# Reordering priorities in the first third of a diffusion-transformer layer on eight cores

## What was changed

Five edits:
- the value products get 10.5 in place of 9, so that scores (10) go first
- normalizing a late tile gets 18 in place of 20, the eviction of its transposes 11 in place of 19, and the head chains of pair 0 get 20 in place of 18
- the rope of pair 0 gets 20 (keys) or 21 (queries) in place of 23
- the rope's first product, `zn * cos`, goes to VectorE or GpSimd, whichever the model has free sooner
- the gate blocks no longer wait as a whole for the end of attention of pair 2: in each block of columns tiles 4 to 11 go first, and only tiles 0 to 3 wait

```diff
+    PO, RP, CH, NX, EG = True, 20, 20, 18, 11
...
-            ends.append(S.spawn(out(j, k2, op), 19))
+            ends.append(S.spawn(out(j, k2, op), EG))
...
-            yield S.spawn(rope(kr[kj], kind, t0 - 4, rb if early else None), 23)
+            yield S.spawn(rope(kr[kj], kind, t0 - 4, rb if early else None), 23 if p else RP + (1 if kind == 'q' else 0))
...
-                    bview(ct[:, ti, :], ((64, 2), (0, 4), (1, 64))), ALU.mult)]
+                    bview(ct[:, ti, :], ((64, 2), (0, 4), (1, 64))), ALU.mult, eng="any" if PO else "dve")]
...
-        chains[p].append(S.spawn(g, 18 if p == 0 else 22))
+        chains[p].append(S.spawn(g, CH if p == 0 else 22))
...
-        av_end = S.spawn(av(), 9)
+        av_end = S.spawn(av(), 10.5)
...
+    GORD = [(nb, t0) for nb in range(2) for t0 in (4, 6, 8, 10, 0, 2)]
+    GORD += [(nb, t0) for nb in range(2, 4) for t0 in (4, 6, 8, 10, 0, 2)]
...
-        yield [proj_end[3], att_end[2]]
+        yield proj_end[3]
...
-        for nb in range(4):
+        last = {nb: max(i for i, x in enumerate(GORD) if x[0] == nb) for nb in range(4)}
+        for n, (nb, t0) in enumerate(GORD):
             yield wev[4, nb]
             w = wslot[4, nb]
-            for t0 in range(0, 12, 2):
-                j = yield banks
...
+            if t0 < 4:
+                yield att_end[2]
+            j = yield banks
...
+            if n == last[nb]:
+                op.then(lambda w=w: w_free.give(w))
...
-        S.spawn(norm_x(tt), 20)
+        S.spawn(norm_x(tt), NX)
```

More of the change, by code:

```diff
@@ L1312, in gates @@
         ends = []
-        for nb in range(4):
+        last = {nb: max(i for i, x in enumerate(GORD) if x[0] == nb) for nb in range(4)}
+        for n, (nb, t0) in enumerate(GORD):
             yield wev[4, nb]
             w = wslot[4, nb]
-            for t0 in range(0, 12, 2):
-                j = yield banks
[L1318 to L1322, removed]
+            if t0 < 4:
+                yield att_end[2]
+            j = yield banks
+            for i in range(2):
+                for k0 in range(0, 16, 4):
+                    op = S.mm([(bank(j)[:, i * 256:(i + 1) * 256], hts(kc, t0 + i), wring[w][:, kc, :], kc == 0, kc == 15) for kc in range(k0, k0 + 4)])
+            ends.append(S.spawn(out(j, t0, nb, op), 24))
+            if n == last[nb]:
+                op.then(lambda w=w: w_free.give(w))
         yield op
```

## The program it belongs to

```python
def attention_and_gates(y, cvec):                 # one layer, D = 2048
    sh1, sc1, g1, sh2, sc2, g2 = adaln(cvec, w_ada, b_ada)
    h = rms_norm(y, norm1_w) * (1 + sc1) + sh1
    q, k, v, u, g = project_mixers(h, w_in)       # q, k: RMS norm by head of 64
    q, k = rope(q), rope(k)                       # latent tokens only
    a = softmax(q1 k1' / 8) - lam * softmax(q2 k2' / 8)      # 8 heads, two maps
    att = rms_norm(a @ v, subln_w) * (1 - lam_init)
    sgu = gelu(u) * (w_s @ layer_norm(gelu(g)) + b_s)        # chunks of 128
    y = y + g1 * (concat(att, sgu) @ w_o)
    h = rms_norm(y, norm2_w) * (1 + sc2) + sh2
    return y + g2 * (square(relu(h @ w1)) @ w2)
```

## Baseline

| quantity | us |
|---|---|
| time, median of 3 | 2481.0 (2478.48 to 2489.12) |
| profiled execution, its own time | 2477.29 |
| its span, slowest core | 2476.3 |
| spans of the eight cores | 2466.2 to 2476.3 |
| TensorE busy | 2362.5 (95%) |
| VectorE busy | 1077.1 (43%) |
| ScalarE busy | 716.7 (29%) |
| GpSimd busy | 202.2 (8%) |

### Profiler output for the unedited kernel

One profiled execution on the slowest core, in us unless ns is written; L12 is line 12 of the kernel. 1 busy time (PEld: TensorE's weight loads), 2 busy tenths in 40 slices (PEclk: granted clock), 3 DMA queues, 4 the chain that ended last, 5 costly groups with the idle time before them and its releaser, 6 DMA issues.

```text
span 2476.3 us, 38379 instructions; the slowest of 8 cores (2466.2 to 2476.3 us)
## 1 busy us (share of the span) xinstructions
PE 2362.5 (95%) x16224; PEld 1365.7 (55%) x16224; DVE 1077.1 (43%) x2150; ACT 716.7 (29%) x1166; POOL 202.2 (8%) x372
## 2 busy tenths in 40 slices
PE   2577999999999999999999999999999999999999
PEld 2357888888788854444444444444444444444444
DVE  2147672754742236454201231332524626528347
ACT  3047665665655553222232001001011010010110
POOL 2101112111101022000110000000000000000000
PEclk7578999999999999999999999999999999999999
DMA  9998786886625167976572222222332423424346
GB/s 207 175 203 169 99 119 104 108 117 109 97 40 91 24 105 140 255 213 133 93 122 52 51 52 51 51 51 51 83 69 57 89 57 69 83 50 80 68 94 189
DMA packets 168728, 252.09 MB, mean 102 GB/s; under 512 B 101104, under 2 KB 106864, under 8 KB 154480
## 3 DMA queue, kind: packets, MB, share of 16 engines
q0 software_dynamic: 54240, 164.94, 39.0%
q1 hardware_dynamic: 114320, 84.69, 14.6%
HBM read 348.80 MB, written 32.67 MB: 154 GB/s over the span
## 4 chain that ended last, share of the span: by engine, by line
PE 90%; DMA 7%; DVE 1%; ACT 1%; another core or an unknown queue 1%; issue 0%; POOL 0%; SPq 0%; DVEq 0%; ACTq 0%; POOLq 0%
PE ps L452 89%; DMA ada<-wa 3%; DMA gpart<-modl 1%; DMA hT<-xm 1%; DMA gp<-gpart 1%; DMA xt<-xs 1%; DMA sv<-t 1%; PE ps L462 0%; DVE hT L514 0%; DVE xn L514 0%; DVE hO L514 0%; ACT hT L485 0%; POOL ada L573 0%; ACT xn L485 0%
## 5 line engine op out<-in xcount | busy, mean ns | idle before, releaser
L452 PE MATMUL ps<-hT,wf 128*128 128x512 bf16 x3072 | 665.0, 379 | 0.0
L452 PE MATMUL ps<-wf,aT 128*128 128x512 bf16 x3072 | 665.0, 379 | 0.0
L452 PEld LDWEIGHTS ps<-wf,aT 128*128 128x128 bf16 x3072 | 300.4, 98 | 362.2 <-issue 0.8
L452 PEld LDWEIGHTS ps<-hT,wf 128*128 128x128 bf16 x3072 | 300.2, 98 | 362.5 <-issue 0.8
L485 ACT ACTIVATE tm<-ps 128x512 f32<-128x512 f32 x192 | 114.2, 597 | 1029.4 <-PE ps L452 1029.4
L452 PE MATMUL ps<-wr,hT 128*128 128x256 bf16 x3072 | 373.2, 278 | 6.6 <-DVE hT L514 6.1
L507 DVE TENSOR_TENSOR aT<-tm 128x512 bf16<-128x512 f32 x192 | 132.7, 692 | 548.2 <-ACT tm L485 545.4
L485 ACT ACTIVATE P<-ps 128x1024 bf16<-128x1024 f32 x304 | 295.3, 1020 | 197.4 <-PE ps L452 197.0
L452 PEld LDWEIGHTS ps<-wr,hT 128*128 128x128 bf16 x3072 | 295.0, 100 | 70.8 <-issue 33.9
L507 DVE TENSOR_TENSOR acc<-acc,ps 128x512 f32<-128x512 f32 x216 | 148.4, 687 | 157.6 <-PE ps L452 156.9
L452 PE MATMUL ps<-VV,P 128*128 128x129 bf16 x2432 | 164.2, 219 | 1.9 <-DVE gst L507 1.9
(11 more groups left out here) (139 smaller groups left out, 1484.7 us busy)
## 6 DMA issues: line engine op xcount, KB each, us to landing
wf<-wf POOLq DMA_DIRECT2D x64, 1024.0 KB, 8.3
wr<-wa POOLq DMA_DIRECT2D x96, 256.0 KB, 7.0
ada<-wa POOLq DMA_DIRECT2D x32, 512.0 KB, 43.7
xt<-xs POOLq DMA_DIRECT2D x14, 1024.0 KB, 11.3
wr<-wqkv POOLq DMA_DIRECT2D x48, 256.0 KB, 11.2
x1d<-xw SPq DMA_DIRECT2D x12, 1024.0 KB, 5.6
x1b<-x1d SPq DMA_DIRECT2D x48, 256.0 KB, 4.0
wo<-wo POOLq DMA_DIRECT2D x32, 256.0 KB, 12.0
```

Source lines behind the costliest of these rows:

```text
L452: ins = e.matmul(o, lhsT=l, rhs=r, start=st, stop=sp, skip_group_check=True)
```

## On the chip

The edit hardly moved the run time (-0.41%).

| quantity | before | after |
|---|---|---|
| time, median, us | 2481.0 | 2472.4 |
| ratio, 95% interval | | 0.9959 (0.9941 to 0.9977) |
| profiled execution, span of the slowest core, us | 2476.3 | 2468.6 |
| span of core 0, us | 2476.3 | 2464.9 |
| TensorE busy (slowest core) | 2362.5 | 2360.8 |

What follows compares the result with a forecast made beforehand. The prediction took TensorE to bound the kernel from about 265 us on, so that only earlier late tiles could shorten it. Its terms, 6 + 1 - 1 = 6 us saved, gave 2475 us, range 2464 to 2486.

Steps and rivals of the forecast that it cites:

- The sum: Whole kernel: 6 us from buffer turns, 1 us from the clock, minus 1 us for GpSimd's rope product; 6 us saved.
- quicker turns of the x buffers: Late tiles, 165 to 265 us: 1 us saved on each of 6 buffer turns, 6 us of the 16.6 idle.
- the clock: TensorE from 165 to 265 us, clock down to 0.66 in two slices: the slower clock returns about 1 us.
- the rope product on GpSimd: Rope product takes 1.26 us on GpSimd against 0.69 on VectorE and delays GpSimd's issues: minus 1 us.
- Scores first and gate blocks: Attention with its fillers, TensorE already busy: these edits only swap one filler for another and buy nothing.
- The way to the other side: GpSimd products and longer-held banks: longer late stretch, some ten 2 us waits at 600-700 us; 2500 us; over 0.5% slower 0.07.

## Afterwards

### Why the prediction was right, and which steps of it were not

The forecast was 2475 us, with a range of 2464 to 2486 and 0.71 on a change within 0.5%. The kernel took 2472.4 us, 0.41% less.

**The main cause.** The late x tiles are normalized and evicted ahead of the head chains of pair 0. The last x tile is asked for at 210.9 us in place of 220.2, TensorE's idle time from 165 to 265 us falls from 13.1 to 5.8 us (means of eight cores), the first scores of attention start 5.8 us earlier (253.3 in place of 259.1), and the first feed-forward matmul 8.1 us earlier. With these priorities put back, and the rest of the change kept, the kernel took 1.0024 of the time before. In no run did the other edits bring time without these priorities; they keep the gain from being lost further on.

**The sum.** The forecast had 6 us from quicker turns of the x buffers, 1 us from the clock and minus 1 us for the rope product on GpSimd. Idle time in the late stretch fell by 7.3 us, and 1.3 us came back as new idle time between 265 and 1120 us. The clock gave back about 2 us. That is an estimate: TensorE's busy time, weighted with what the granted clock lacked in each slice of 10 us, comes to 2.9 us in the late stretch before and 0.7 after (means of eight cores); on core 0 the granted clock there rose from 0.93 to 1.00. Together this is 8.2 us, and the first feed-forward matmul came 8.1 us earlier. So both gains were put a little low, and the mechanism behind them holds: buffers come free earlier, and the longest landing of an x tile falls from 14.8 to 9.3 us (means; 15.4 to 9.3 on core 0).

**The rope product: a charge that was not there.** It was charged 1 us for delaying GpSimd's issues, with 1.26 us for one product. That time is of another instruction, the rope's closing sum; the first product takes 1.15 us on GpSimd and 0.68 on VectorE. Only 4 of its 48 go to GpSimd, 3 of them in pair 0. On core 0 the first runs from 199.7 to 200.9 us, and the next issue, at 203.7 us, waits for VectorE; the other two come after the last x issue. With the product back on VectorE alone the last x tile is asked for at 211.6 us, with it on either engine at 210.9 (means), so it delays no issue. The kernel took 0.9975 of the time before with the product back, and 0.9959 with the whole change; the intervals overlap, and that the product helps is likely and isn't shown. First scores started 2.9 us later with it back, but most of that is order: 900 projection matmuls ran ahead of them on core 0 in place of 876, and these 24 more are 2.6 us of work that is done early and not left for later.

**Scores first and gate blocks: the step that failed.** The forecast said that they only swap one filler for another and buy nothing. Alone that is so or worse: the scores alone took 1.005, the gate blocks alone 1.0018. But the late tiles alone took 1.0018 as well. Moving the tiles forward raised two problems further on, and the gain was there only when both were solved:
- More projections run before attention starts (900 matmuls of core 0 in place of 840 with the tiles alone, 876 in the changed kernel), so that fewer fillers are left for it. With value products first, each group of scores takes 24 filler matmuls, in 4.18 us. In the kernel with the tiles alone the fillers ran out at 732 us, and value products then waited 2.12 us at a time for exponentials, 9.4 us in all on core 0. With the gate blocks added, that gap was filled, and the same waits came at 873 to 889 us; this kernel took 1.0022. With the scores first a group takes 16 fillers in 3.30 us, and none of these waits is left on core 0. This is shown by one edit: with tiles, gate blocks and scores first, and the rope product as before, the kernel took 0.9975, where the same without the scores first took 1.0022.
- With the scores first attention ends earlier (844.1 us in place of 883.2) and leaves gate blocks behind it. With the old order of gate tiles the last two output weights, 4 MB each, enter GpSimd's queue ahead of u weights that are needed sooner, and TensorE waits 3.9 us for a u weight on core 0 and 3.4 to 6.9 us on the others; the whole change without its gate edit took 1.0006, with TensorE busy all of 700 to 800 us. Keeping the old gate order and asking for these two output weights only when the fifth u weight has landed took 0.9964. So what the gate edit gives is its order of transfers. Its other half, the earlier start, changes no instruction of this kernel. The Trainium skill, "DMA: Bandwidth & Descriptors", section "Two DMAs through the same engine are not ordered", says that within one queue of one DMA engine descriptors start in order. The trace fits: on core 0 the slowest part of a u weight took 28.1 us with the third output weight asked for at 882 us, and 22.5 us with it at 901 us.

**The way to the other side.** The forecast saw new waits of 2 us each, some ten of them, at 2500 us. Waits for exponentials of up to 2.2 us did come when the tiles were moved alone, six on core 0. They came from a lack of fillers and not from GpSimd. They cost more than the tiles had gained: idle time rose by 9.6 us after it had fallen by 6.7, and behind the waits the granted clock fell to 0.66 in two slices of 10 us.

What stays open: which of the four priorities of the late tiles does most was not tried, and neither were the late tiles with the scores first alone. The estimates of what the clock cost come from one profile of each kernel.

### What to carry to other kernels

In a kernel whose busiest engine is always fed from a stock of filler work, an edit that starts the fed stage earlier also takes fillers from it: look at how many each step of the stage uses and whether they last to its end. Test such edits together and by leaving one out. Here the late tiles, the scores first and the gate blocks were each worth nothing or less alone (1.0018, 1.005, 1.0018) and make 0.9959 with the rope product. With the tiles or the gate blocks left out the gain is lost. It was lost too with the scores and the rope product both left out, while the rope product alone, left out, took little of it. An earlier start of the stage is no gain in itself when more fillers were done ahead of it: count both. When a stage ends earlier, look next at the order of the large transfers behind it.

### What the runs showed of the hardware

Where the fillers had run out, the gap was the same in group after group: TensorE stood still 2.12 us for two exponentials of 128x1024 that took 1.94 us together. Such gaps cost more than their length. With the late tiles alone the granted clock of core 0 stood at 0.66 of full speed from 735 to 755 us, with TensorE busy 12.4 us of the 20, and 16 value products took up to 1.89 us in place of 1.07. On GpSimd the rope's first product took 1.15 us against 0.68 on VectorE, and it did its work beside the issues of x tiles, most of which took 0.53 us and one 1.02. The slowest 0.25 MB part of a u weight landed after 27.6 to 32.1 us on the eight cores when the last two output weights were asked for at 882 and 896 us, and after 17.6 to 22.5 us when they were asked for at 901 and 920 us (both times of core 0).
